# Another order for the opening and group-border products, and the mask behind the scores in the first two groups

### Which function is being tuned?

```python
h = rms_norm(x, ln_mix_pre[l])
proj = jnp.einsum('bsd,de->bse', h, w_in[l])
c_q, c_kv, k_r, sb_qkv, q_m, gate_logits = jnp.split(proj, IN_SPLITS, axis=-1)
c_q = rms_norm(c_q, q_norm[l]); c_kv = rms_norm(c_kv, kv_norm[l])
...
o_mla = causal_softmax_attention(q_full, k_full, v_mla, (MLA_NOPE + MLA_ROPE) ** -0.5)
o_sb = stick_breaking_attention(sq[:, :, 0], sk[:, :, 0], sv[:, :, 0], SB_DIM ** -0.5)
o_mem = memory_cross_attention(q_m.reshape(b, s, MEM_HEADS, MEM_DIM), mkv[:, :, 0], mkv[:, :, 1], MEM_DIM ** -0.5)
...
x = x + rms_norm(y, ln_mix_post[l])
u = jnp.square(jax.nn.relu(jnp.einsum('bsd,df->bsf', rms_norm(x, ln_mlp_pre[l]), w_mlp_up[l])))
x = x + rms_norm(jnp.einsum('bsf,fd->bsd', u, w_mlp_down[l]), ln_mlp_post[l])
```

### Which lines change?

- Opening: position rows are loaded after the first group's tokens; the memory tokens are loaded once projection 12 of the first group is complete, the store of its normalised rows follows them, and the second group's tokens are loaded once its projection 5 (now the last) is complete. The memory's value weights are loaded behind the first group's projection weights.
- First group: keys and queries now come ahead of the memory's keys and values, which come ahead of the second group's rows and the first group's latent values.
- Later groups: six projections (`EARLY`, 6 to 11) of the next group are put ahead of the group's low-rank queries, which may start at unit 6 of the group (unit 1 before); the others (`LATE`) follow, with 5 last.
- `normed` of a group's heads goes to other units, and for the fourth pair of heads the move of the sums (`moved`) goes behind the side work.
- In groups 0 and 1 of a sequence, the mask of a stick-breaking diagonal tile is added behind the scores, not ahead of them.

```diff
@@ -210,7 +210,7 @@
-        return 4 if by_reciprocal(i) else 3 if U[i][2] < 3 else 1
+        return 4 if by_reciprocal(i) else 1 if i == NU - 1 else 3 if U[i][1] % NG or U[i][2] == 3 else 2
     hT = at("hT", [128, 8, TG], BF16, 74.25)
@@ -315,7 +315,14 @@
-    JORDER = [0, 1, 2, 5, 6, 3, 4, 7, 8, 9, 10, 11, 12, 13, 14, 15, 16, 17]
+    EARLY = [6, 7, 8, 9, 10, 11]
+    LATE = [0, 1, 2, 12, 13, 3, 4, 14, 15, 16, 17, 5]
+
+    def jorder(n):
+
+        return EARLY + LATE if n else [0, 1, 2, 6, 7, 3, 4, 8, 9, 10, 11, 12, 13, 14, 15, 16, 17, 5]
+
+    SUMQ, SUMKV, SCALE = {0: 7, 1: 13}, {0: 9, 1: 15}, {0: 13, 1: 5}
     PREPS = [("x", 0), ("m", 0), ("x", 1), ("x", 2), ("x", 3), ("x", 4), ("m", 1), ("x", 5), ("x", 6), ("x", 7)]
@@ -347,16 +354,27 @@
+        for j in jorder(0):
+            yield ("pj", 0, j), d["w1"][j]
         for n in range(NQ):
-            for j in JORDER:
-                yield ("pj", n, j), d["w1"][j]
-            if n % NG == 0:
-                for j in range(4):
-                    yield ("mk", n // NG, j), d["wmk"][j]
             yield ("uk", n, 3), d["wlow"][0]
-            yield ("uv", n, 3), d["wlow"][1]
+            if n:
+                yield ("uv", n, 3), d["wlow"][1]
+                if n + 1 < NQ:
+                    for j in EARLY:
+                        yield ("pj", n + 1, j), d["w1"][j]
             for i, j in enumerate((2, 5, 7)):
                 yield ("uq", n, j), d["wlow"][2 + i]
+            if n == 0:
+                for j in range(4):
+                    yield ("mk", 0, j), d["wmk"][j]
+                yield ("uv", 0, 3), d["wlow"][1]
+            if n + 1 < NQ:
+                for j in LATE if n else EARLY + LATE:
+                    yield ("pj", n + 1, j), d["w1"][j]
+                if (n + 1) % NG == 0:
+                    for j in range(4):
+                        yield ("mk", (n + 1) // NG, j), d["wmk"][j]
         for j in range(24):
@@ -460,39 +478,45 @@
-        def project(n):
+        def project(n, js):
             yield ("mm", 0)
             evicted(("tr", "x", n, 3))
-            for j in JORDER:
+            for j in js:
                 yield from chunk(("pj", n, j), TG)
-                if j == 6:
+                if j == SUMQ[n > 0]:
                     yield from square_sum(("sumq", n), n, (0, 1, 2))
-                if j == 8:
+                if j == SUMKV[n > 0]:
                     yield from square_sum(("sumkv", n), n, (3, 4))
-                if j == 13:
+                if j == SCALE[n > 0]:
                     yield ("after", pj.at[("sumkv", n)][1])
-            for tb in range(4):
-                yield from rows(("v", n), tb)
-
-        def lowrank(n):
+            if js[-1] == 5:
+                for tb in range(4):
+                    yield from rows(("v", n), tb)
+
+        def chunk_of(key):
+            wi = WORDER[key]
+            e.wait_ge(s_w[wi % NW], 16 * (wi // NW + 1))
+            return wch[wi % NW]
+
+        def low_keys(n):
             yield ("mm", 0)
             e.wait_ge(s_cq, 5 * n + 5)
-
-            def chunk_of(key):
-                wi = WORDER[key]
-                e.wait_ge(s_w[wi % NW], 16 * (wi // NW + 1))
-                return wch[wi % NW]
-
             w = chunk_of(("uk", n, 3))
...
             yield from small(("kr", n), [(c["f2"], yk[:])])
+
+        def low_values(n):
+            yield ("mm", 0)
             w = chunk_of(("uv", n, 3))
...
                                                   w[:, 4 * k:4 * k + 4, :].rearrange("p a b -> p (a b)")) for k in range(2)])
+
+        def low_queries(n):
             if n:
-                yield ("from", first[(n, "unit")] + 1)
+                yield ("from", first[(n, "unit")] + 6)
+            yield ("mm", 0)
             w = [None] * 3
...
@@ -527,13 +552,22 @@
             if n == 0:
+                yield from turn(("m", 0), 2, 4, None)
+            if n >= 0:
+                yield from low_keys(n)
+            if n > 0:
+                yield from low_values(n)
+                if n + 1 < NQ:
+                    yield from project(n + 1, EARLY)
+            if n >= 0:
+                yield from low_queries(n)
+            if n == 0:
                 yield from memory(0)
-            if n >= 0:
-                yield from lowrank(n)
-            if n == 0:
+                yield ("after", pj.at[("uq", 0, 5)][1])
                 yield from turn(("x", 1), 4, 2, None)
+                yield from low_values(0)
             if n + 1 < NQ:
-                yield from project(n + 1)
+                yield from project(n + 1, LATE if n > 0 else jorder(n + 1))
                 if (n + 1) % NG == 0 and n >= 0:
@@ -558,13 +592,18 @@
             if kind == "sb":
-                if kb >= 4 * g:
+                diagonal = kb >= 4 * g
+                ahead = diagonal and g >= 2
+                if ahead:
                     for i2 in range(2):
...
                     m = e.matmul(z[:, i2, c0:TG], sbk[ks][po:po + 64, hp, kc], sbq[n % 2][hp][po:po + 64, c0:TG],
-                                 start=kb < 4 * g, stop=True, skip_group_check=kb >= 4 * g)
+                                 start=not ahead, stop=ahead or not diagonal, skip_group_check=diagonal)
+                if diagonal and not ahead:
+                    for i2 in range(2):
+                        m = e.matmul(z[:, i2, c0:c0 + 128], ident, c["mneg_sb"], start=False, stop=True, skip_group_check=True)
             elif kind == "mem":
...
@@ -726,14 +766,12 @@
             roots(key, ntb)
-            if key == ("x", 0):
-                first_angles()
         def prepare_second():
-            for tb, fill in enumerate((("mk", 0, 3), ("mv", 0, 0), ("mv", 0, 1), ("uk", 0, 0))):
+            for tb, fill in enumerate((("uk", 0, 3), ("uq", 0, 0), ("uq", 0, 2), ("uq", 0, 4))):
                 yield ("fill", pj.at[fill][1])
                 stats(("x", 1), [tb])
-            yield ("fill", pj.at[("uk", 0, 2)][1])
+            yield ("fill", pj.at[("uq", 0, 5)][1])
             roots(("x", 1), 4)
@@ -801,8 +839,8 @@
                 norm(i - 1)
-            for c_ in (i - 3, i - 1):
-                if closes(c_, "mla") and later(c_) == i - c_:
+            for c_ in (i - 3, i - 2):
+                if closes(c_, "mla") and later(c_) == i - c_ and c_ < NU - 1:
                     norm(c_)
...
@@ -889,16 +927,18 @@
                 elif j < 14:
+                    if (n, j) == (1, 10):
+                        e.wait_ge(s_sst, 16 * NQ // 2)
                     i = e.tensor_copy(out=sbk[ks][:, j - 10, :], in_=z)
...
                 i.then_inc(pj.free[slot], 1)
-                if n == 0:
+                if n == 0 and j > 5:
                     for _ in itertools.islice(ropes, 2):
                         pass
-                if j == 13:
+                if j == SCALE[n > 0]:
                     yield ("fill", pj.at[("sumkv", n)][1], 1)
@@ -908,12 +948,12 @@
                                                in1=rq[:] if k < 3 else rkv[:], op0=ALU.mult, op1=ALU.mult).then_inc(s_cq, 1)
-            for tb in range(4):
+            for tb in range(4 if js[-1] == 5 else 0):
                 yield ("fill", pj.at[("v", n, tb)][1], 0)
...
-        def lowrank(n):
+        def low_keys(n):
             t = n % NG
...
@@ -942,18 +985,25 @@
-        def memory(b, n):
-            if b:
-                yield ("at", 4)
-            scaled(("m", b), 2, n)
+        def memory_rows(b, n):
             for kp in range(2):
...
                 turned(("m", b), kp, 2, 4, C_GMEM)
+
+        def memory(b, n):
+            if b:
+                yield ("at", 4)
+                scaled(("m", b), 2, n)
+                yield from memory_rows(b, n)
             for j in range(4):
...
                 e.tensor_copy(out=memK[:, j, :], in_=ps[:, 6 + slot, 0:256]).then_inc(pj.free[slot], 1)
+                if b == 0:
+                    if j == 0:
+                        yield ("fill", pj.at[("uq", 0, 5)][1], 1)
+                    scaled(("x", 1), j + 1, -1, j)
             for tb in range(2):
@@ -961,8 +1011,6 @@
             if n2 == 0:
-                for _ in itertools.islice(ropes, 6):
-                    pass
                 scaled(("x", n2), 4, n)
@@ -974,13 +1022,23 @@
             if n == 0:
+                yield from memory_rows(0, -1)
+            if n >= 0:
+                yield from low_keys(n)
+            if n > 0:
+                yield from low_values(n)
+                if n + 1 < NQ:
+                    yield from project(n + 1, EARLY)
+            if n >= 0:
+                yield from low_queries(n)
+            if n == 0:
                 yield from memory(0, -1)
-            if n >= 0:
-                yield from lowrank(n)
-            if n == 0:
                 yield from prepare(1, 0, -1)
+                yield from low_values(0)
             if n + 1 < NQ:
-                yield from project(n + 1)
+                yield from project(n + 1, LATE if n > 0 else jorder(n + 1))
```

(53 more changed lines are left out.)

### What did one profiled run look like?

The page is one execution under the profiler, slowest core; times in us unless marked ns, Lnnn a source line. Parts: engine busy times, 40 slices in busy tenths (PEclk is TensorE's granted clock), DMA queues, the critical chain, the costliest instruction groups (busy, mean ns, idle before and its releaser), DMA issues.

```text
span 3061.9 us, 48628 instructions; the slowest of 8 cores (3052.2 to 3061.9 us)
## 1 busy us (share of the span) xinstructions
PE 2803.0 (92%) x15600; PEld 1380.8 (45%) x15600; DVE 1323.8 (43%) x2334; ACT 1696.4 (55%) x2577; POOL 491.8 (16%) x475
## 2 busy tenths in 40 slices
PE   5788889799887979989999999999999999999998
PEld 2333333333333333333234444444666666666665
DVE  5455454543456545453344333334443343343433
ACT  2256789899766788989983333333232332332332
POOL 1011011010000101001114444444310010010100
PEclk9899999999999999999999999999999999999999
DMA  9454457152334525515476222226712112121110
GB/s 190 79 98 87 87 86 94 49 80 39 87 74 89 83 63 83 85 30 73 61 151 130 90 90 90 91 93 188 227 35 70 36 51 54 36 70 36 36 56 28
DMA packets 146015, 250.47 MB, mean 82 GB/s; under 512 B 42672, under 2 KB 78640, under 8 KB 143728
## 3 DMA queue, kind: packets, MB, share of 16 engines
q0 software_dynamic: 58000, 106.15, 22.4%
q1 hardware_dynamic: 87776, 141.21, 14.9%
HBM read 272.85 MB, written 72.22 MB: 113 GB/s over the span
## 4 chain that ended last, share of the span: by engine, by line
PE 79%; DVE 6%; issue 6%; ACT 6%; DMA 3%; POOL 0%; DVEq 0%; ACTq 0%; SPq 0%; POOLq 0%
PE ps L1681 15%; PE ps L1712 14%; PE ps L1372 8%; PE ps L429 8%; PE ps L1376 5%; PE ps L619 4%; PE ps L615 4%; PE ps L1357 4%; PE ps L602 3%; PE ps L573 3%; PE ps L566 3%; PE ps L593 2%; PE ps L442 2%; ACT t_aT L769 2%; PE ps L460 2%
## 5 line engine op out<-in xcount | busy, mean ns | idle before, releaser
L1681 PE MATMUL ps<-t_h2T,t_wup 128*128 128x256 bf16 x4096 | 522.8, 273 | 0.0
L1741 ACT ACTIVATE t_rl<-ps 128x256 bf16<-128x256 f32 x512 | 194.3, 383 | 579.3 <-PE ps L1681 557.4
L1712 PE MATMUL ps<-t_wdn,t_uT 128*128 128x512 bf16 x2028 | 512.6, 379 | 0.0
L1681 PEld LDWEIGHTS ps<-t_h2T,t_wup 128*128 128x128 bf16 x4096 | 400.8, 98 | 145.1
L1811 DVE TENSOR_TENSOR t_uT<-t_rl 128x256 bf16<-128x256 bf16 x512 | 218.2, 434 | 548.2 <-ACT t_rl L1741 528.8
L789 ACT ACTIVATE t_ef<-ps 128x1024 f32<-128x1024 f32 (+2 forms) x320 | 288.3, 901 | 187.1 <-PE ps L566 185.4
L429 PE MATMUL ps<-t_hT,t_wch 128*128 128x512 bf16 (+1 forms) x1408 | 350.0, 383 | 36.0 <-DMA t_wch<-w 15.7
L1372 PE MATMUL ps<-t_hTc,t_wg 128*128 128x512 bf16 x1344 | 317.5, 379 | 0.0
L1416 ACT ACTIVATE t_gt<-ps,t_cols 128x512 f32<-128x512 f32 x168 | 115.3, 687 | 354.6 <-PE ps L1372 353.8
L769 ACT ACTIVATE t_aT<-ps 128x1024 bf16<-128x1024 f32 (+2 forms) x320 | 288.8, 903 | 31.9 <-PE ps L619 31.4
L781 ACT ACTIVATE t_scr<-t_ef 128x1024 bf16<-128x1024 f32 (+2 forms) x320 | 298.7, 934 | 0.0
(11 more groups left out here) (174 smaller groups left out, 3057.3 us busy)
## 6 DMA issues: line engine op xcount, KB each, us to landing
t_wch<-w POOLq DMA_DIRECT2D x144, 256.0 KB, 4.6
t_rx<-x SPq DMA_DIRECT2D x32, 512.0 KB, 7.8
out<-t_rx SPq DMA_DIRECT2D x32, 512.0 KB, 3.4
t_x<-out SPq DMA_DIRECT2D x16, 1024.0 KB, 6.5
out<-t_x SPq DMA_DIRECT2D x15, 1024.0 KB, 4.3
t_og<-oscr SPq DMA_DIRECT2D x8, 1536.0 KB, 11.1
t_wch<-wlow POOLq DMA_DIRECT2D x40, 256.0 KB, 4.7
t_xs<-x SPq DMA_DIRECT2D x16, 512.0 KB, 7.5
```

The lines of the kernel that those rows point to most:

```text
L1681: m = e.matmul(ps[:, slot, 0:UT], wup[f // 4][:, k, (f % 4) * 128:(f % 4 + 1) * 128], h2T[n % 2][:, k, :], start=k == 0, stop=k == 7)
L1712: m = e.matmul(ps[:, 4 + z, :], uT[j % NU_T][:, tb * 128:(tb + 1) * 128], wdn[f // 4][:, f % 4, half * 512:(half + 1) * 512], start=f == 0 ...
```

### What were the times without the change?

| | before |
|---|---|
| time, median of 3 runs | 3062.56 us (3062.4 to 3207.21) |
| profiled execution, its own time | 3063.48 us |
| span of its slowest core | 3061.9 us |
| TensorE (PE) busy | 2803.0 us, 92% |
| ScalarE (ACT) busy | 1696.4 us, 55% |
| VectorE (DVE) busy | 1323.8 us, 43% |
| chain that ended last | PE 79%, DVE 6%, issue 6%, ACT 6%, DMA 3% |

### What did the forecast say?

The prediction took TensorE's waits for projection weights to bound the opening and TensorE itself the stretch from about 1650 us. Gains of 9 + 2 + 3 = 14 us, less 1 us, gave 3050 us, between 3036 and 3064 us.

### Faster or slower?

The edit saved 1.0% of the run time.

| | before | after |
|---|---|---|
| time, median | 3065.27 us (6 runs) | 3032.93 us (6 runs) |
| ratio of the times | | 0.9897, 95% interval 0.988 to 0.9914 |
| profiled execution, its own time | 3063.48 us | 3032.35 us |
| span of its slowest core | 3061.9 us | 3030.8 us |
| TensorE (PE) busy | 2803.0 us, 92% | 2765.1 us, 91% |

The account below looks back on a forecast made before the run.

Parts of the forecast that it names:

- The opening, counted as 9 us of waits and 2 us of clock: Opening: moved loads remove 9 of 14.4 us of TensorE's waits for projection weights; shorter gaps add 2 us through the clock.
- The clock's term: Opening: the granted clock, 0.93 before, sags less after shorter gaps, a gain of 2 us.
- The step that took 3 MB of the moved 6 MB to go ahead of the last weights: Opening: 3 MB of the moved loads went ahead of the last weights, up to 15 us at 190 GB/s.
- Group 0, counted as a loss of 1 us for memory tokens and second rows that arrive later: Behind the opening: memory tokens and second rows now arrive later, a loss of 1 us.
- The borders, counted as 3 us in all: Borders between groups: later queries' products and moved sums gain 3 us; most waits are successive 0.7 us evictions, which stay.
- The mask, counted as 0: Mask behind the scores: the 16.2 us wait for a score bank only moves to another product of the same unit, 0.
- That the gain arrives at the end unshortened: From about 1650 us TensorE is always busy, so what the attention part gains ahead of that reaches the end whole.

### Why was the prediction wrong?

The forecast was 3050 us, between 3036 and 3064; the measured time was 3032.93 us, so the gain was about two and a half times the 12.6 us forecast. The direction was right, and "within 2%" was.

**The main cause of the measured outcome** is the opening's loads: moved alone, with all orders of products as before, they shortened the opening by 13.5 us (97.2 to 83.7 us, median of the cores) and the span of the median core by 13.4 of 32.6 us (means over executions, 3058.7, 3045.3 and 3026.1 us). Nearly as large is the timing of the norms, that is, of the moves, logarithms and multiplies by which a head pair's sums are applied: put back alone, it cost 12.3 us of span (3038.4 us) and brought the time from 3032.93 to 3045.35 us. The third is group 0's own order of side products: put back alone, it made that group and the span 4.7 us longer. With at most 1.4 us for the mask and a loss of 1.6 us for the new order of the next group's projections, these add up to 30.2 of the 32.6 us.

**The opening, counted as 9 us of waits and 2 us of clock.** The mechanism held: the waits for weight chunks fell (19.1 to 6.4 us on one core, with the loads alone moved), a chunk landed 5.1 us after its issue in place of 10.7 us, and the half-speed products behind the first wait went away. The size was small: 15.0 us in place of 11. The clock's term was the worse one: on the core that the forecast had read, the waits for chunks fell by 7.6 us (15.3 to 7.7), near the 9, but the busy time of the same 213 products fell by 4.5 us (52.59 to 48.13) in place of 2, as the granted clock rose from 0.91 to 0.98. This core's opening became 11.9 us shorter, close to the 11; it took 95.7 us before where others took up to 100.9 us, so it was a poor stand-in for the median. The step that took 3 MB of the moved 6 MB to go ahead of the last weights was wrong as well: on another core all of these transfers were issued by 64.64 us, ahead of the last weight chunk at 73.59 us. (3 MB at 190 GB/s are also 16 us, not 15.)

**Group 0, counted as a loss of 1 us for memory tokens and second rows that arrive later.** By stage this step failed most. The group took 11.9 us less. The forecast had no term for the new order of its products. The runs gave 4.7 us for that order: on one core, where it was 6.5 us, TensorE was idle for 3.5 us less and its 632 products took 2.9 us less of busy time (granted clock 0.97 for 0.94). They gave 4.4 us for the new order of the projections of group 1, which are worked off within group 0, and these are given back later. Norms and mask came to 1.4 and 1.3 us, no more than a stage's median moves with nothing changed in it, so that the four add up to 11.8 us is in part luck. The loads gave nothing here (139.6 us with them alone, 139.3 before).

**The borders, counted as 3 us in all, since evictions of 0.7 us follow one another whatever the order.** By cause this step failed most. The net was near, 4.5 us over groups 1 to 7, for the wrong reason. The timing of the norms alone is worth 12.3 us of span, and the new order of projections takes 7.0 us back in these groups (1357.6 for 1350.6 us with the old norms). The forecast had looked at the evictions, most of which stayed: on one core the waits for them went from 19.8 to 14.1 us and from 19.0 to 14.6 us. The cost lay in what stood ahead of a new group's first units on VectorE and ScalarE: at one border 6.66 us from the second unit's scores to the first side product with the norms at their old place, and 4.32 us with them moved. In group 5, where only the last head pair's place differs, its old place cost 3.1 us (162.3 for 159.2 us).

**The mask, counted as 0.** With it ahead again the median core took 3027.5 for 3026.1 us on average, too little to tell from nothing, and the ratio of the times, 0.9906, lies inside the changed kernel's interval of 0.988 to 0.9914. The wait for a score bank did move in part from the mask (16.2 to 13.7 us on one core) to the scores (16.6 to 20.9 us).

**That the gain arrives at the end unshortened.** It did: gates and MLP took 1469.1 and 1467.7 us.

What stays open: how the opening's gain divides over the moved transfers, and how the norms' gain divides over the head pairs. With only the multiplies of the first three pairs in the first group of a sequence put back, the median core took 3029.7 us on average, 3.6 us more, but its four executions scatter from 3025.4 to 3032.6 us; the rest, some 9 us, falls by difference to the last pair, whose place was not put back by itself. Groups 2, 3 and 6 are 3.4 to 4.8 us longer in the changed kernel. With all orders and norms of the later groups put back, group 3 returned to 267.7 us, but groups 2 and 6 stayed 2.0 and 2.4 us longer than before and group 7 was 3.5 us shorter, though none of their own steps was changed. Side products are dealt out between the attention units by a quota, and a shift ahead moves them against the units; that this is the cause was not tested. A difference of 3 us in the median of one group is therefore no evidence for any part, unless all eight cores show it, as they do in group 5.

### What carries over to other kernels?

Where weights stream in through a small ring and TensorE waits for them, look at the time from issue to landing, and move every transfer that isn't needed yet behind the stream, whichever engine issues it. At a border between stages, look at what stands ahead of the new stage's first link on each engine: closing work of the old stage that nobody waits for (here sums, a logarithm, an exponential, multiplies) belongs a few units behind it. And a wait in the list is a full price only if nothing else would hold the engine at that place: where a wait for evictions grew by 2.6 us, another close by shrank by 2.4 us. Judge such a small step by several executions: the one that was profiled here had a span 1.9 us shorter, while the mean of four was 3.6 us longer.

### What did the runs show of the hardware?

TensorE's granted clock sank well into the attention part, not only at the start. With group 0's side products in their old order it was 0.74 over 20 us of that group, while VectorE was busy for 16.18 of them and TensorE was counted as busy for 13.91 us. A share of busy time near 70% therefore hid products that ran in part at half speed. Over the whole group the new order brought the clock from 0.94 to 0.97 on that core, and the busy time of the same 632 products from 106.7 to 103.8 us. A dip of 0.83 over 20 us stayed, earlier in the group.

Weight chunks issued by GpSimd landed 11.2 us after their issue beside a store and loads issued by SyncE, and 6.2 us after it where the store and the token loads came later.
